# RMS norms by way of token columns: squares summed on VectorE, one-column totals, and a spread by ones times diagonals

**Trace summary.** One profiled execution on the slowest core, in us unless ns is written; L12 is line 12 of the kernel. 1 busy time (PEld: TensorE's weight loads), 2 busy tenths in 40 slices (PEclk: granted clock), 3 DMA queues, 4 the chain that ended last, 5 costly groups with the idle time before them and its releaser, 6 DMA issues.

```text
span 2372.5 us, 24298 instructions
## 1 busy us (share of the span) xinstructions
PE 2233.7 (94%) x10224; PEld 1789.4 (75%) x10224; DVE 775.1 (33%) x1108; ACT 855.2 (36%) x1248; POOL 877.7 (37%) x364
## 2 busy tenths in 40 slices
PE   6999999999998999999999979977799998999997
PEld 4877778877786777788888857766588876788886
DVE  3001112943312335421021056355622323633201
ACT  4235553435423434433133232343322223333321
POOL 3431224442232615344444422422244442444442
PEclk8999999999898999999999989999899999999999
DMA  4322232231523422433323212311133322333331
GB/s 147 102 68 107 88 112 94 89 89 71 172 104 124 133 90 98 151 111 103 98 89 100 78 66 94 121 63 54 59 102 98 98 90 62 98 97 98 98 98 45
DMA packets 61987, 228.75 MB, mean 96 GB/s; under 512 B 6996, under 2 KB 7380, under 8 KB 61366
## 3 DMA queue, kind: packets, MB, share of 16 engines
q1 hardware_dynamic: 61878, 227.19, 29.4%
HBM read 225.07 MB, written 2.10 MB: 96 GB/s over the span
## 4 chain that ended last, share of the span: by engine, by line
PE 85%; DVE 9%; ACT 4%; issue 1%; DMA 1%; POOL 0%; DVEq 0%; ACTq 0%
PE bank L245 15%; PE bank L246 15%; PE bank L247 15%; PE bank L1198 4%; PE bank L1197 4%; PE bank L1196 4%; DVE ml_acc L694 2%; PE bank L263 2%; PE bank L264 2%; PE bank L265 2%; PE bank L281 2%; PE bank L283 2%; PE bank L282 2%; PE bank L304 2%; PE bank L485 1%
## 5 line engine op out<-in xcount | busy, mean ns | idle before, releaser
L225 POOL TENSOR_TENSOR wlo<-raw,whi 128x1024 fp32r<-128x1024 f32 x360 | 877.5, 2443 | 1460.3 <-ACT whi L220 1460.2
L245 PE MATMUL bank<-hhi,whi 128*128 128x512 f32 x1440 | 569.4, 395 | 2.8 <-DVE gu L2072 2.0
L246 PE MATMUL bank<-hlo,whi 128*128 128x512 f32 x1440 | 563.4, 391 | 0.0
L247 PE MATMUL bank<-hhi,wlo 128*128 128x512 f32 x1440 | 563.3, 391 | 0.0
L220 ACT ACTIVATE whi<-raw 128x1024 fp32r<-128x1024 f32 x360 | 378.1, 1054 | 482.5 <-PE bank L1198 205.4
L245 PEld LDWEIGHTS bank<-hhi,whi 128*128 128x128 f32 x1440 | 272.4, 189 | 63.7 <-issue 6.2
L246 PEld LDWEIGHTS bank<-hlo,whi 128*128 128x128 f32 x1440 | 272.3, 189 | 57.4 <-issue 1.5
L247 PEld LDWEIGHTS bank<-hhi,wlo 128*128 128x128 f32 x1440 | 272.1, 189 | 57.2
L1196 PE MATMUL bank<-ff_uhi,whi 128*128 128x512 f32 x256 | 100.0, 391 | 0.0
L1197 PE MATMUL bank<-ff_ulo,whi 128*128 128x512 f32 x256 | 99.6, 389 | 0.0
L1198 PE MATMUL bank<-ff_uhi,wlo 128*128 128x512 f32 x256 | 99.6, 389 | 0.0
(11 more groups left out here) (455 smaller groups left out, 3458.8 us busy)
## 6 DMA issues: line engine op xcount, KB each, us to landing
raw<-in_stream_dram SPq DMA_DIRECT2D x408, 512.0 KB, 3.6
x<-in_xT_dram SPq DMA_DIRECT2D x4, 512.0 KB, 5.2
resid<-in_xT_dram SPq DMA_DIRECT2D x1, 2048.0 KB, 7.4
out_dram<-result SPq DMA_DIRECT2D x4, 512.0 KB, 2.6
na_bias<-in_rpb_dram SPq DMA_DIRECT2D x1, 1792.0 KB, 7.3
x_mem<-in_memT_dram SPq DMA_DIRECT2D x1, 1024.0 KB, 4.9
ctx<-in_ctxT_dram SPq DMA_DIRECT2D x1, 1024.0 KB, 9.6
consts<-in_consts_dram SPq DMA_DIRECT2D x1, 704.0 KB, 10.7
```

The lines of the kernel that those rows point to most:

```text
L225: q.e.tensor_tensor(wlo[c % SLOTS][:], raw[c % SLOTS][:], whi[c % SLOTS][:].bitcast(F32), ALU.subtract).then_inc(*lo_made.up(*NAMES[c]))
L245: e.matmul(out, wh[:, w], hi[:, k, 0:cols], start=(k == 0), stop=False)
L246: e.matmul(out, wh[:, w], lo[:, k, 0:cols], start=False, stop=False)
L247: i = e.matmul(out, wl[:, w], hi[:, k, 0:cols], start=False, stop=(k == KT - 1))
```

**Starting point.**

| what | value |
| --- | --- |
| time, median of 3 (lowest to highest) | 2375.61 us (2372.93 to 2377.14) |
| the profiled execution, its own time | 2374.24 us |
| the profiled execution, its span | 2372.5 us |
| TensorE matmuls busy | 2233.7 us (94%) |
| TensorE weight loads busy (overlap matmuls) | 1789.4 us (75%) |
| VectorE busy | 775.1 us (33%) |
| ScalarE busy | 855.2 us (36%) |
| GpSimd busy | 877.7 us (37%) |
| chain that ended last: TensorE, VectorE, ScalarE | 85%, 9%, 4% |
| mean granted TensorE clock | 0.972 |

**Task.**

```python
def rmsnorm(x, g):
    xf = x.astype(jnp.float32)
    y = xf * lax.rsqrt(jnp.mean(xf * xf, axis=-1, keepdims=True) + EPS)
    return (y * g.astype(jnp.float32)).astype(x.dtype)

# first block
proj = rmsnorm(x, g_mix) @ w_in
...
kv = rmsnorm(mem, g_mem) @ w_mem_kv
...
x = x + mixed @ w_out
u = rmsnorm(x, g_mlp) @ w_ff1
x = x + square(relu(u)) @ w_ff2
# second block
hc = rmsnorm(ctx, norm1_g) * (1 + sc1c) + sh1c
hx = rmsnorm(x, norm1_g) * (1 + sc1) + sh1
x = x + g1 * token_mixer(hx @ w_in_2, ...)
x = x + g2 * conv_ffn(rmsnorm(x, norm2_g) * (1 + sc2) + sh2)
return rmsnorm(x, final_norm_g)
```

**Change tried.**

- The accumulator `acc` takes the square of tile 0; VectorE adds the squares of tiles 1 to 5 to it. `total` then multiplies three tiles (the accumulator and the squares of tiles 6 and 7) by one column of ones, with the squares as the stationary operand: for every 128 tokens one column of sums, tokens on the partitions.
- ScalarE's root and VectorE's reciprocal work on 128x4 (128x2 for memory and context). Four diagonals (identity times the column) and one matmul of ones by the 128x512 diagonals (`spread`) put the inverse root on all partitions again, in a bank of PSUM that the scaling reads. For the mlp norm ScalarE copies it to SBUF.
- The square root's table is loaded at tile 4 of the squares, no longer ahead of the root.
- At the start the order of the first four weight tiles is interleaved with the token tiles, one chunk is split ahead of the root, and the identity is fetched by a load of its own.
- Memory's norm: its total and root stand inside the last query head, its scaled tiles are made before that head's modulation rows, and the last modulation turn stands behind the first memory-key matmuls.

The diff, without the list of loads and the placing of the tokens norm (3 buffers instead of 4, spread in bank 4):

```diff
@@ -247,10 +247,13 @@
...
-    def group_unit(q, names, hi, lo, ready, cols=S):
+    GROUP_FIRST = [(k, i) for k in range(2) for i in range(3)] + [(0, 3), (1, 3)]
+    GROUP_AT_START = [(0, 0), (1, 0), (0, 1), (1, 1), (2, 0), (2, 1), (0, 2), (1, 2), (2, 2), (3, 0), (3, 1), (3, 2), (0, 3), (1, 3), (2, 3), (3, 3)]
+    def group_unit(q, names, hi, lo, ready, cols=S, first=GROUP_FIRST):
         e, held = q.e, [begin(*name) for name in names]
-        order = [(k, i) for k in range(2) for i in range(3)] + [(0, 3), (1, 3)] + [(k, i) for k in range(2, KT - 2) for i in range(4)]
+        order = first + [(k, i) for k in range(len(first) // 4, KT - 2) for i in range(4)]
         order += [(k, i) for i in range(4) for k in range(KT - 2, KT)]
@@ -284,44 +287,80 @@
...
+    LAST_ADDED = KT - 3
+    NORM_COLS = {"mix": 164, "mem": 168, "ctx": 172, "mlp": 176, "tokens": 180, "ffn": 232, "final": 236}
     class Norm:
-        def __init__(self, name, src, n, at, bufs=2, sums=7):
-            self.name, self.src, self.n, self.bank, self.bufs = name, src, n, sums, bufs
+        def __init__(self, name, src, n, at, bufs=2, sums=7, spread=7):
+            self.name, self.src, self.n, self.bank, self.bufs, self.to, self.toks = name, src, n, sums, bufs, spread, n // P
             self.sq = [place(f"{name}_sq{i}", at + i * n / 256, [P, n]) for i in range(bufs)]
-            self.r = place(f"{name}_r", at + bufs * n / 256, [P, n])
+            self.diag = place(f"{name}_diag", at + bufs * n / 256, [P, n // P, P])
+            self.acc = place(f"{name}_acc", at + (bufs + 1) * n / 256, [P, n])
+            self.r = bank[spread][:, 0:n]
+            self.col = small[:, NORM_COLS[name]:NORM_COLS[name] + TT]
         def square(self, q, k):
+            if k == KT // 2:
+                q.e.preload_act_table(ACT.Sqrt)
             if k >= self.bufs:
-                q.wait_ge(*norm_pe.at(self.name, k - self.bufs))
-            q.e.activation(self.sq[k % self.bufs][:], self.src[:, k, 0:self.n], ACT.Square).then_inc(*norm_act.up(self.name, "sq", k))
+                q.wait_ge(*self.square_taken(k - self.bufs))
+            dst = self.acc if k == 0 else self.sq[k % self.bufs]
+            q.e.activation(dst[:], self.src[:, k, 0:self.n], ACT.Square).then_inc(*norm_act.up(self.name, "sq", k))
+        def square_taken(self, k):
+            return norm_act.at(self.name, "sq", 0) if k == 0 else norm_dve.at(self.name, "sum", k)
         def add(self, q, k):
+            if 1 <= k <= LAST_ADDED:
+                q.wait_ge(*norm_act.at(self.name, "sq", k))
+                if k > 1:
+                    q.wait_ge(*norm_dve.at(self.name, "sum", k - 1))
+                q.e.tensor_tensor(self.acc[:], self.acc[:], self.sq[k % self.bufs][:], ALU.add).then_inc(*norm_dve.up(self.name, "sum", k))
+        def total(self, q):
             q.wait_ge(*set_dve.at("ones"))
-            q.wait_ge(*norm_act.at(self.name, "sq", k))
-            if k == 0:
-                q.wait_ge(*emptied(self.bank))
-                fill(self.bank, self.name, "sum")
-            q.e.matmul(bank[self.bank][:, 0:self.n], ones[:], self.sq[k % self.bufs][:], start=(k == 0),
-                       stop=(k == KT - 1)).then_inc(*norm_pe.up(self.name, k))
+            q.wait_ge(*emptied(self.bank))
+            fill(self.bank, self.name, "sum")
+            for k in range(LAST_ADDED, KT):
+                q.wait_ge(*(norm_dve.at(self.name, "sum", k) if k == LAST_ADDED else norm_act.at(self.name, "sq", k)))
+                src = self.acc if k == LAST_ADDED else self.sq[k % self.bufs]
+                for tt in range(self.toks):
+                    i = q.e.matmul(bank[self.bank][:, tt:tt + 1], src[:, tt * P:(tt + 1) * P], ones[:, 0:1],
+                                   start=(k == LAST_ADDED and tt == 0), stop=(k == KT - 1), skip_group_check=True)
+            i.then_inc(*norm_pe.up(self.name, "total"))
         def root(self, q):
-            q.e.preload_act_table(ACT.Sqrt)
             q.wait_ge(*set_dve.at("eps"))
-            q.wait_ge(*norm_pe.at(self.name, KT - 1))
-            q.e.activation(self.r[:], bank[self.bank][:, 0:self.n], ACT.Sqrt, bias=epsc, scale=1.0 / D).then_inc(*norm_act.up(self.name, "root"))
+            q.wait_ge(*norm_pe.at(self.name, "total"))
+            q.e.activation(self.col[:, 0:self.toks], bank[self.bank][:, 0:self.toks], ACT.Sqrt, bias=epsc, scale=1.0 / D).then_inc(*norm_act.up(self.name, "root"))
             take(norm_act, self.name, "sum")
...
             q.wait_ge(*norm_act.at(self.name, "root"))
-            q.e.reciprocal(self.r[:], self.r[:]).then_inc(*norm_dve.up(self.name, "r"))
+            q.e.reciprocal(self.col[:, 0:self.toks], self.col[:, 0:self.toks]).then_inc(*norm_dve.up(self.name, "inverse"))
+            q.wait_ge(*norm_dve.at(self.name, "inverse"))
+            q.wait_ge(*got["ident"].at("in"))
+            for tt in range(self.toks):
+                q.e.tensor_scalar(self.diag[:, tt, :], ident, self.col[:, tt:tt + 1], None, ALU.mult).then_inc(*norm_dve.up(self.name, "diag", tt))
+        def spread(self, q):
+            q.wait_ge(*emptied(self.to))
+            fill(self.to, self.name, "r")
+            q.wait_ge(*norm_dve.at(self.name, "diag", self.toks - 1))
+            q.e.matmul(self.r, ones[:], self.diag[:].rearrange("p t c -> p (t c)"), start=True, stop=True).then_inc(*norm_pe.up(self.name, "spread"))
         def scale(self, q, k, gain):
-            q.wait_ge(*norm_dve.at(self.name, "r"))
+            q.wait_ge(*norm_pe.at(self.name, "spread"))
             if k >= self.bufs:
                 q.wait_ge(*norm_dve.at(self.name, "lo", k - self.bufs))
-            q.e.scalar_tensor_tensor(self.sq[k % self.bufs][:], self.src[:, k, 0:self.n], gain, self.r[:], ALU.mult,
+            q.e.scalar_tensor_tensor(self.sq[k % self.bufs][:], self.src[:, k, 0:self.n], gain, self.r, ALU.mult,
                                      ALU.mult).then_inc(*norm_dve.up(self.name, "scaled", k))
+            if k == KT - 1:
+                take(norm_dve, self.name, "r")
@@ -423,9 +462,9 @@
...
     def start_pe(q):
-        for k in range(KT):
-            norm_mix.add(q, k)
-        group_unit(q, [("sbq", i) for i in range(4)], hhi, hlo, norm_mix.tile)
+        norm_mix.total(q)
+        norm_mix.spread(q)
+        group_unit(q, [("sbq", i) for i in range(4)], hhi, hlo, norm_mix.tile, first=GROUP_AT_START)
         for name in [("sbq", i) for i in range(4, KT)] + [("sbk", i) for i in range(KT)]:
@@ -436,11 +475,12 @@
...
             norm_mix.square(q, k)
+        split_high(q)
         norm_mix.root(q)
-        split_high(q, LEAD)
+        split_high(q)
         for k in range(KT):
             norm_mix.high(q, k, hhi)
-            if k == 0:
+            if k in (0, 2):
                 split_high(q)
@@ -465,6 +505,8 @@
...
     def start_dve(q):
+        for k in range(KT):
+            norm_mix.add(q, k)
         norm_mix.invert(q)
@@ -893,10 +935,11 @@
...
                 tile_unit(q, ("xq", 2 * h + k), x_query_bank(h, k), hhi, hlo)
+                if h == 3 and k == 0:
+                    norm_mem.total(q)
+            if h == 3:
+                norm_mem.spread(q)
             mod_units(q, 16 + h, 4)
-            if 1 <= h < 3:
-                for k in range(4 * (h - 1), 4 * h):
-                    norm_mem.add(q, k)
             q.wait_ge(*x_act.at("q squared", h, 1))
@@ -904,8 +947,10 @@
...
             i.then_inc(*x_pe.up("q norms", h))
-            mod_turn(q, 16 + h, 4)
+            if h < 3:
+                mod_turn(q, 16 + h, 4)
         group_unit(q, [("memk", i) for i in range(4)], memhi, memlo, norm_mem.tile, cols=M)
+        mod_turn(q, 19, 4)
         for i in range(4, KT):
@@ -936,19 +981,20 @@
...
                 take(x_act, "xq", 2 * h + k)
+                if h == 3 and k == 0:
+                    norm_mem.root(q)
             split_high(q, 2)
+            if h == 3:
+                split_high(q)
+                for k in range(KT):
+                    norm_mem.high(q, k, memhi)
             if 1 <= h < 3:
...
                     norm_mem.square(q, k)
-            if h == 2:
-                norm_mem.root(q)
             q.wait_ge(*x_pe.at("q norms", h))
...
             take(x_act, "x q norms", h)
-        split_high(q)
-        for k in range(KT):
-            norm_mem.high(q, k, memhi)
         split_high(q, 3)
@@ -979,11 +1025,14 @@
...
         for h in range(X_HEADS):
-            if h == 2:
+            if h == 3:
                 norm_mem.invert(q)
+                norm_mem.tiles_dve(q, memhi, memlo, lambda k: col("g_mem", k))
             mod_copy(q, 16 + h, 4)
             mod_add(q, 16 + h, 4)
-        norm_mem.tiles_dve(q, memhi, memlo, lambda k: col("g_mem", k))
+            if 1 <= h < 3:
+                for k in range(4 * (h - 1), 4 * h):
+                    norm_mem.add(q, k)
```

(63 more changed lines are left out.)

**Estimate beforehand.** TensorE was taken to set the pace almost everywhere (94% of the span matmuls), with gaps at the norms. Gains of 15.5 + 8 + 5 + 5 - 2 = 31 us gave 2345 us, range 2334 to 2358.

**Outcome.** About level: a run takes 0.44% less time than it did.

The changed kernel takes 2363.15 us (median of 5 runs, 2361.85 to 2368.1); the kernel before took 2372.93 us beside it. The ratio is 0.9956, 95% interval 0.9945 to 0.9966: faster by 0.44%, about 10 us of the 31 that were forecast, and outside the range.

The account below looks back on a forecast made before the run.

Parts of the forecast that it names:

- the shorter links at three other norms: Token norm, norm before the feed-forward and norm at the end: each gains about 2.6 us, 8 us together.
- Memory's norm: Memory's norm: about 5 us drop from TensorE, while the 5.88 us wait for a weight chunk stays.
- four pairs of ones-matmuls: Output projection: some 4 pairs between useful matmuls go, at 0.86 us each.
- spreads and a copy: Output projection: the added spreads and a copy take 2 us back.
- gains little, since its squares still have to come: Context norm, beside the output projection: little gain claimed, no size given.
- Ones-matmuls in the stream: Output projection 4, feed-forward 4, merge 6, last down-projection 4 pairs go: 18 times 0.86, 15.5 us.
- The estimate was 4.9 us: Token norm, last useful matmul to first scaling: 7.6 us before, an estimated 4.9 afterwards, gaining about 2.6.
- the last eight of the 24 one-column matmuls: Token norm's link: eight one-column matmuls counted, 0.9 us, at 1.68 us for 15.
- The start: Start, where TensorE waits until 27.39: shorter VectorE operations and the interleaved group gain about 5 us.
- the rival: Diagonals and sums on the chain, stretched beside GpSimd: some twenty cost 40 us, time 2385 us; slower by over 0.2%: 0.03.

**Why the prediction missed.**

The kernel became 10 us faster and not 31 mainly because the output projection (the product with `w_out`, beside which the context and mlp norms run) and the start of the feed-forward layer behind it lost 13.9 us to the new form of these two norms. With the context norm and the mlp norm put back and the five others left changed, the kernel took 2349.17 us, and the stretch from the first output-projection matmul to the first matmul of the second feed-forward layer was 158.6 us, as before the change (158.5), where the changed kernel took 172.4. The context norm alone, put back, gave 9.4 us of it, the mlp norm alone 4.5. Against the forecast, which had this stage gain 1.4 us, that is 15.3 us; the shorter links at three other norms, forecast as 8 us and measured as -0.7, are another 8.7. Memory's norm gave 5.3 us more than forecast and hid part of both.

The forecast had said of this stage that four pairs of ones-matmuls go (3.4 us), that spreads and a copy take 2 back, and that the context norm "gains little, since its squares still have to come". That is the step that failed. The squares no longer went at ScalarE's pace: each buffer was freed by one of VectorE's sums, the first of which took 2.55 us while GpSimd was splitting weights (0.43 us is the median), and the last ones stood behind a residual addition and a table load of ScalarE. TensorE stood still for 10.6 us, where the ones-matmuls before had filled all but 1.5. It came back at half the clock (granted 0.50 from 966.2 to 971.5 us): 0.43 us per matmul, where 0.23 is full speed. And the spread of the inverse root stood behind a whole weight tile, so that VectorE and ScalarE began to scale the context's tiles 43.8 us into the stage (34.9 before). That scaling goes at two tiles per weight tile, and the stage ends late if it starts late: 8.9 of the 13.9 us. No single wait carries all of it: with the sums given to TensorE 3.4 us came back, with the spread one step earlier 3.6, with the totals moved behind two more tiles 2.8, though in that last run the wait of 10.6 us was gone altogether. The mlp norm's part is the way from that first scaling to the first feed-forward matmul, 39.8 us where 36.5 had been. With its additions of 0.68 us between VectorE's scalings a pair of context tiles took 5.9 us instead of 5.3; and behind the last weight tile TensorE waited 1.6 and 1.8 us for VectorE's last sum and ScalarE's last square, and the clock was 0.73 in the 10 us around it (1.00 with that norm put back). How the 3.3 us divide between the two, no run tells. The last 1.7 us were lost behind the first feed-forward matmul, at a granted clock of 0.66 in its first 5 us (15 matmuls, where 22 ran at 1.00 with either norm put back). Why the clock is low there only with both norms changed stays open.

The Trainium skill, "TensorE: Matmul & The Clock Gate", section "Part 1: The HAM clock gate", says that the clock depends on how busy the array has been recently, and gives 426.7 and 215.7 ns from one matmul of 512 columns to the next at 1.2 and 2.4 GHz. The trace agrees at the low level, with 0.43 us at a granted clock of 0.50; at 1.00 the step here is 0.227 us, 5% above the page's figure, and the measurement decides.

The other terms, one by one:

- Ones-matmuls in the stream, 18 pairs or 15.5 us: right where nothing else happened. The second feed-forward layer gained 3.5 us, the merge 6.0 up to its last matmul, the last down-projection 3.5, together 13.0 where 14 pairs or 12.0 had been forecast. The other four pairs stood in the output projection.
- Shorter links at the token norm, the feed-forward norm and the end, forecast as 8 us: -0.7. The token norm lost 1.8 us, the others gained 0.7 and 0.4. The estimate was 4.9 us from the last matmul to the first scaling, where 7.6 had been; it took 9.5 (from 1364.5, one step behind the start of the last matmul, to 1374.04). The chain of the changed kernel at the token norm has the terms:

```profile
1365.41 0.69 DVE tokens_acc L321
...
1366.24 4.16 PE bank L331 x24
...
1370.42 0.27 ACT small L338
...
1370.72 0.19 DVE small L344
...
1370.93 0.89 DVE tokens_diag L348 x4
...
1371.96 2.06 PE bank L354 x2
```

  The reciprocal did fall from 3.36 to 0.19 us. But the forecast let only the last eight of the 24 one-column matmuls stand in the link. All 24 did, since VectorE's last sum came when TensorE was already idle, and they took 4.16 us where eight at 0.11 had been counted; the spread took 2.06, at a granted clock of 0.50, where 0.86 had been counted. This is read from the trace alone; no run tests it.
- Memory's norm, forecast as 5 us: 10.3 for its stage in the profiled execution, and 6.6 and 6.8 in two of the six other runs with the same code there, which had stretches at a lower clock. Besides 4.5 us of ones-matmuls (16, busy time), TensorE's waits there fell from 11.8 to 5.9 us: those for the squares (2.8) and for a modulation row (1.5) went. The wait for the first memory tiles stayed in good part, as forecast, 5.4 us of 7.2.
- The start, forecast as 5: TensorE's first useful matmul came 5.0 us earlier (22.42 for 27.39), and 3.4 us were left, as it then waited 3.8 us for tiles inside the group.
- That VectorE beside GpSimd makes the kernel slower than before was the rival. It held for single sums (2.55 us) and not for the kernel as a whole.

The mixers lost 1.3 us beside a new wait of 2.2 us for a VectorE copy of queries, in the changed kernel and with two norms put back alike. No run isolates its cause; it stays open.

**What to carry to other kernels.**

A filler is worth more than its busy time says: the ones-matmuls cost 0.86 us per tile, but where they stood before a wait they covered it and kept TensorE at its full clock (granted 1.00 in two windows of the output projection, 0.73 and 0.66 without them); where nothing waits (the feed-forward layers, the merge) removing them gave all of it. When work moves from a queue that is full to an engine that is "idle on average", read that engine's queue at the very place: what stands ahead of the moved work, and what stands behind it. And in-order engines make the position of a short producer (a spread of 0.45 us) as important as its length: it should stand where its input is ready, not one tile later.

**What the runs showed of the hardware.**

- One-column matmuls are bound by their weight loads here. In the feed-forward norm 24 of them (records of the trace, two for each of 12 in the code) went in 2.7 us at full clock, with loads busy 2.66 of 2.80 us; in the token norm they took 4.16 us at a granted clock of 0.65, with loads busy 4.09 of 4.20 us. With the context norm's sums on TensorE, 32 of them with waits of 3.9 us in between left a clock of 0.62 in the 10 us behind; whether the columns or the waits did it, no run separates.
- The same code can run at either clock. In one query head TensorE was busy for 5 us at a granted clock of 1.00 in the changed kernel and at 0.50 in the run with the context totals moved to a later place, though the code up to there does not differ.
- VectorE beside GpSimd: the operations slowed down are those with two operands in SBUF. At the start, GpSimd split weights from 22.67 to 27.83 us. In that time VectorE's subtraction of two SBUF tiles took 2.45 and 2.08 us (0.68 for the next one, when GpSimd had ended), while the scaling, which now reads the inverse root from PSUM, took 0.75 (the kernel after, timeline):

```profile
22.67 5.16 POOL L225 TENSOR_TENSOR wlo<-raw,whi 128x1024 fp32r<-128x1024 f32 x2 [2.46 <-ACT whi L220]
...
23.14 2.45 DVE L377 TENSOR_TENSOR hlo<-mix_sq,hhi 128x512 fp32r<-128x512 f32 x1
25.62 0.75 DVE L360 SCALAR_TENSOR_TENSOR mix_sq<-x,cols,bank 128x512 f32<-128x512 f32 x1
26.29 2.08 DVE L377 TENSOR_TENSOR hlo<-mix_sq,hhi 128x512 fp32r<-128x512 f32 x1
```

  Before, the same scaling with its inverse root in SBUF took up to 2.84 us beside GpSimd; afterwards none of the eight took more than 0.75. The Trainium skill, "GPSIMD Engine Reference", section "1. Specifications", says that GpSimd's way to SBUF is shared with VectorE and contended by VectorE's instructions with two SBUF inputs. The trace agrees: 2.45 and 2.08 us with two inputs in SBUF, 0.75 with one.
